# Low gate parts on GpSimd and an earlier root in a decoder step on one Trainium2 core

## The chip, the core and the metric

The kernel runs on one core of a Trainium2 chip. The engines are TensorE (PE, matrix products, with PEld its weight loads), VectorE (DVE), ScalarE (ACT), GpSimd (POOL) and SyncE (SP, which here only issues loads). They run side by side and order themselves by semaphores. The metric is the device time of one execution in microseconds. The times of the kernel before are the median of three runs, 1184.46 us (1183.52 to 1186.24).

## The reference, cut to what matters

One layer of a decoder for 256 prompt tokens and 8 sample tokens, all in float32:

```python
z = u @ w_in        # q,k,v of differential attention, q,k,v of sparse attention, indexer, gate_A, gate_B
A = differential attention:  p = softmax(q k^T / 8 + alibi) per map;  attn = p[0] - lam * p[1]
    o = attn @ v;  o = o * rsqrt(mean(o*o) + eps) * subln_g * (1 - lam_init)
B = sparse attention: index scores = sum_h w_h * relu(q_idx k_idx / 8), keep the top 64 keys per query, softmax, @ v
m = (sigmoid(gate_A) * (A @ w_a_up) + sigmoid(gate_B) * (B @ w_b_up)) @ w_out
h = layer_norm(alpha * u + m)
y = layer_norm(alpha * h + PEER(h))          # product-key retrieval over 16384 experts
```

The sample tokens also attend to 256 past keys each, in pages of a cache.

## The kernel before, in words

Tokens lie along the free axis, features on the 128 partitions. A weight tile is 128 x 1024 float32 and passes through a ring of four buffers that SP loads. A product with full precision is made of three products with a rounded 32-bit format: ScalarE copies the weights rounded (the high part), another engine subtracts this from the raw weights (the low part), and PE multiplies high by high, high by low and low by high. A weight tile so takes 24 matrix products of 264 columns.

The program has one instruction list for each engine, written out by hand; nothing reorders them, and each engine waits where its list has a wait. The stages are: 30 tiles of the combined projection (until about 101 us), the attention stage with the 16 gate tiles woven in, the two up-projections, the output projection, layer norm, the router, 128 blocks of expert inputs, and 128 blocks of expert outputs. The change lies in the attention stage.

In it PE alternates between attention products and gate tiles. Gate tile n (`gate_tile`, L1671) needs its high part (ScalarE, `gate_high`, L701) and its low part. Low parts 0 and 1 are made by GpSimd (`first_gate_low`, L523), 2 to 13 by DVE (`gate_low`, L1092), placed by hand in DVE's list; tiles 14 and 15 are plain float32 products without parts. Two buffers of high parts, two of low parts and two PSUM banks alternate, so part n + 2 waits for tile n.

Sample b's keys come through two key buffers: GpSimd issues the page loads (`load_keys`, L488) once the scores of sample b - 2 are read (`k_used`), adds the token's own key (`new_key`, L516), and PE computes `sample_scores(b)` (L1690).

Attention products go through three PSUM banks in rotation. `UNIT_ORDER` (L104) names the units; a unit uses the bank of the unit three before it, and PE's `fill` waits until that was drained. DVE's list in this stage is: index scores (L1047 to L1050), scores and row maxima of the six differential units (L1065, L1068), selection of the top keys in eight turns of MAX8 and MATCH_REPLACE8 with low parts 2 and 3 between turns (L1081, L1084), sparse masks (L1105) with parts 4 and 5, softmax of the differential maps (L1112 to L1122), part 6, the six sparse units with part 7 in the middle, and the sample's selection. ScalarE takes exponentials (L676), evacuates banks, copies gates out (`evac_gate`, L685) and high parts in.

The differential outputs are normalised by the root of their mean square. ScalarE squares them (L729), PE sums the squares in unit `rms0` (L1787), DVE scales (L1151), ScalarE takes the root (L752), DVE inverts it and spreads it over a diagonal (L1208, L1209), PE multiplies that by ones in units `spread0` and `spread1` (L1822), and DVE multiplies the outputs (L1214) and applies the gain (L1195). After gate tile 13 ScalarE applies the sigmoid to 14 gates (L717). The sample's values (`sample_values`, L1806) are multiplied then, DVE picks out each token's rows (`pick`, L1197), PE sums them (L1832), and the sample's own root follows (L778).

Of the kernel before, what the change touches and what calls it, by code (L numbers as in the profile page):

```python
# [31 lines left out]
P = 128  # L32
# [27 lines left out]
EARLY_GATES = 14  # L60
UP_AT = Z_TILES + GATE_TILES
# [53 lines left out]
def build_program(nc, x_t, weights, experts_u, experts_v, k_cache, v_cache,  # L115
                  page_table, sub_keys, params, consts, alibi, sample_bias, kv_out, y_out):
    with ExitStack() as ctx:
# [155 lines left out]
        head_w = c(2 * 8 + 8)  # L273
        wsel = c(2 * TS)
# [203 lines left out]
        def _(pool):  # L478
# [53 lines left out]
            pool.wait_ge(S["k_used"], 1)  # L532
            load_keys(2)
            first_gate_low(1)
            pool.wait_ge(S["k_used"], 2)
            load_keys(3)
            for b in range(2, TS):
                new_key(b)
                if b + 2 < TS:
                    pool.wait_ge(S["k_used"], b + 1)  # L540
                    load_keys(b + 2)
# [82 lines left out]
        def _(act):  # L624
# [33 lines left out]

            for u, unit in enumerate(SCORE_UNITS):
# [41 lines left out]
            def gate_high(n):  # L701
                raw, sem, count = ring_tile(Z_TILES + n)
                act.wait_ge(sem, count)
                if n >= 2:

                    act.wait_ge(S["tiles_done"], Z_TILES + n - 1)
                act.activation(halves_of(z_hi, n, D), raw, ACT.Copy).then_inc(S["gate_hi_made"], 1)

# [10 lines left out]
            gate_high(0)  # L719
            gate_high(1)  # L720
# [5 lines left out]
            for u in range(2):  # L726
# [3 lines left out]
                .then_inc(S["rms_square"], 1)  # L730
            next_gate(6)
# [39 lines left out]
            evac_gate(EARLY_GATES)  # L771
# [9 lines left out]
            act.activation(token_cols(diff_hi, TP, T), o_diff[:, :, TP:T], ACT.Copy).then_inc(S["diff_hi_made"], 1)  # L781
            evac_gate(EARLY_GATES + 1)
# [190 lines left out]
        def _(dve):  # L973
# [126 lines left out]
            select([(0, P), (1, P)], S["sel_prompt"], {3: 2, 6: 3})  # L1100

            for qt in range(2):
# [5 lines left out]
                gate_low(4 + qt)  # L1108
# [27 lines left out]
            gate_low(9)  # L1136
            await_unit(dve, "isum")
# [12 lines left out]
            await_unit(dve, "rms0")  # L1150
            drain_unit(dve.tensor_scalar(rms8, bank("rms0")[:, 0:8], 1.0 / P, EPS, ALU.mult, ALU.add), "rms0")  # L1151
            await_drained(dve, "rms0")
            dve.sem_inc(S["rms_recip"], 1)
# [14 lines left out]
            gate_low(13)  # L1168

# [24 lines left out]
            def rms_scale(o):  # L1194
# [1007 lines left out]
```

## Time and profile before

| | |
|---|---|
| median of three runs | 1184.46 us |
| the profiled execution | 1184.25 us, its span 1182.6 us |
| busy share of the span | PE 96%, DVE 69%, ACT 43%, POOL 35% |
| mean granted TensorE clock | 0.987 of full speed |
| the attention stage | from 101.3 to 240.3 us |

A profile names an instruction by engine and by line of the kernel, with the tiles that it writes and reads. "Idle before" is the time in which the engine did nothing just ahead of the instruction, and the name behind the arrow is what released it. PE's rows are pipelined, so the pace of a group is read from one start to the next start. The chain of waits follows the work that ended last back from the end of the program.

### The profile page before, as it was taken

What the parts mean: (1) busy time and instruction counts of PE and PEld (TensorE: products, weight loads), DVE (VectorE), ACT (ScalarE), POOL (GpSimd) and SP (SyncE); (2) the same over time, 40 slices, a digit from 0 to 9 for tenths busy, and PEclk for the clock granted to TensorE, in tenths of its full rate; (3) what the DMA queues carried; (4) which work ended last, traced back from release to release, by engine and by line L of the source; (5) the groups of instructions that cost most, each with busy time, mean ns of one, the idle gap of its engine ahead of it and who ended that gap; (6) DMA issues with size and microseconds to landing.
All of it is one profiled execution on the core that took longest, in us unless ns stands there. A gap on an engine that the chain in (4) does not pass through costs nothing.

```text
span 1182.6 us, 22893 instructions
## 1 busy us (share of the span) xinstructions
PE 1139.8 (96%) x7721; PEld 1028.1 (87%) x7721; DVE 818.8 (69%) x1833; ACT 506.4 (43%) x939; POOL 417.1 (35%) x227
## 2 busy tenths in 40 slices
PE   7999898898999999999999999999999999999997
PEld 7998677488799999999999999998888888878885
DVE  4446956446799899976666777735777678657665
ACT  4333454433434444445444444444333333334433
POOL 1002323033366677685666666662000003000000
PEclk9999889899999999999999999999999999999999
DMA  6765749244244554553444334445555558545552
GB/s 245 259 217 180 216 137 355 90 148 167 77 143 137 170 182 155 192 176 130 139 142 140 133 136 142 142 143 195 182 200 190 193 194 334 165 146 194 187 191 85
DMA packets 55829, 205.44 MB, mean 174 GB/s; under 512 B 6336, under 2 KB 6336, under 8 KB 55392
## 3 DMA queue, kind: packets, MB, share of 16 engines
q1 hardware_dynamic: 48960, 177.30, 44.2%
q0 software_dynamic: 6528, 27.20, 6.8%
q8 instruction: 24, 0.39, 0.1%
q10 hardware_dynamic: 288, 0.31, 0.1%
q14 instruction: 29, 0.24, 0.1%
HBM read 201.41 MB, written 3.38 MB: 173 GB/s over the span
## 4 chain that ended last, share of the span: by engine, by line
PE 84%; DVE 6%; POOL 4%; issue 3%; ACT 2%; DMA 0%; POOLq 0%; DVEq 0%; ACTq 0%
PE psum L2008 29%; PE psum L1949 9%; PE psum L1939 9%; PE psum L1940 9%; PE psum L1982 5%; PE psum L1611 5%; PE psum L1615 4%; PE psum L1612 4%; POOL w_lo L597 4%; DVE small L1049 1%; PE psum L1911 1%; PE psum L1853 1%; PE psum L1814 1%; PE psum L1597 1%; PE psum L1678 1%
## 5 line engine op out<-in xcount | busy, mean ns | idle before, releaser
L597 POOL TENSOR_TENSOR w_lo<-ring,w_hi 128x1024 fp32r<-128x1024 f32 x116 | 300.3, 2596 | 142.2 <-ACT w_hi L852 142.2
L1939 PE MATMUL psum<-h_hi,w_hi 128*128 128x272 f32 x1024 | 260.7, 293 | 0.0
L1940 PE MATMUL psum<-h_lo,w_hi 128*128 128x256 f32 x1024 | 254.3, 281 | 0.0
L887 ACT ACTIVATE w_hi<-ring 128x1024 fp32r<-128x1024 f32 x128 | 135.7, 1061 | 211.9 <-PE psum L2008 208.0
L852 ACT ACTIVATE w_hi<-ring 128x1024 fp32r<-128x1024 f32 x128 | 135.6, 1060 | 203.5 <-PE psum L1940 141.7
L1940 PEld LDWEIGHTS psum<-h_lo,w_hi 128*128 128x128 f32 x1024 | 192.9, 188 | 0.0
L1939 PEld LDWEIGHTS psum<-h_hi,w_hi 128*128 128x128 f32 x1024 | 192.6, 188 | 0.3 <-issue 0.2
L2008 PE MATMUL psum<-w_hi,cells_hi 128*128 128x512 f32 x512 | 158.7, 391 | 0.0
L1450 DVE TENSOR_TENSOR w_lo<-ring,w_hi 128x1024 fp32r<-128x1024 f32 x128 | 156.0, 1218 | 2.8 <-ACT w_hi L887 2.8
L2008 PE MATMUL psum<-w_hi,cells_lo 128*128 128x512 f32 x512 | 157.7, 389 | 0.0
L1949 PE MATMUL psum<-h_hi,w_lo 128*128 128x264 f32 x1024 | 146.2, 285 | 3.1 <-POOL w_lo L597 2.8
L2008 PE MATMUL psum<-w_lo,cells_hi 128*128 128x512 f32 x512 | 137.3, 389 | 0.0
L1949 PEld LDWEIGHTS psum<-h_hi,w_lo 128*128 128x128 f32 x1024 | 132.8, 188 | 4.5 <-POOL w_lo L597 4.5
L2008 PEld LDWEIGHTS psum<-w_hi,cells_lo 128*128 128x128 f32 x512 | 96.1, 188 | 20.1
L2008 PEld LDWEIGHTS psum<-w_lo,cells_hi 128*128 128x128 f32 x512 | 96.0, 188 | 20.1 <-DVE w_lo L1450 0.2
L2008 PEld LDWEIGHTS psum<-w_hi,cells_hi 128*128 128x128 f32 x512 | 95.3, 188 | 20.4 <-issue 0.8
L1441 DVE CAST cells_hi<-arena 128x256 fp32r (+1 forms) x128 | 42.2, 330 | 99.6 <-PE psum L2008 99.5
L1430 DVE TENSOR_SCALAR work<-psum,work 128x128 f32<-128x128 f32 x256 | 86.9, 401 | 0.0
L1611 PE MATMUL psum<-x_hi,z_hi 128*128 128x264 f32 x240 | 62.7, 295 | 8.6 <-DVE x_lo L984 8.6
L1476 DVE TENSOR_TENSOR arena<-psum,arena 128x256 f32<-128x256 f32 (+32 forms) x72 | 22.1, 308 | 70.4 <-ACT psum L906 70.4
L1982 PE MATMUL psum<-work 128*128 128x128 f32 x512 | 67.4, 275 | 1.0 <-ACT arena L859 1.0
L990 DVE TENSOR_TENSOR z_lo<-ring,z_hi 128x1024 fp32r<-128x1024 f32 x30 | 36.7, 1225 | 45.3 <-ACT z_hi L641 45.3
(313 smaller groups left out, 1851.9 us busy)
## 6 DMA issues: line engine op xcount, KB each, us to landing
ring<-experts_u_dram SPq DMA_DIRECT2D x128, 512.0 KB, 3.2
ring<-experts_v_dram SPq DMA_DIRECT2D x128, 512.0 KB, 3.2
ring<-weights_dram SPq DMA_DIRECT2D x78, 512.0 KB, 3.4
arena<-k_cache_dram POOLq DMA_DIRECT2D x16, 576.0 KB, 6.5
arena<-v_cache_dram POOLq DMA_DIRECT2D x16, 512.0 KB, 7.5
kv_out_dram<-arena POOLq DMA_DIRECT2D x1, 2244.0 KB, 8.7
arena<-alibi_dram POOLq DMA_DIRECT2D x1, 1664.0 KB, 9.5
xt<-x_t_dram SPq DMA_DIRECT2D x2, 528.0 KB, 5.8
```

The lines of the kernel that those rows point to most:

```text
L597: pool.tensor_tensor(halves_of(w_lo, k, D), raw, halves_of(w_hi, k, D), ALU.subtract)\
L852: act.activation(halves_of(w_hi, k, D), raw, ACT.Copy).then_inc(S["u_hi_made"], 1)
L887: act.activation(halves_of(w_hi, k, D), raw, ACT.Copy).then_inc(S["v_hi_made"], 1)
L1430: last = dve.tensor_scalar(p2[:, 4 * q + k, :], iota_near, slots[:, 1, t0 + k:t0 + k + 1], slots[:, 2, t0 + k:t0 + k + 1], ALU.is_equal, A ...
L1450: dve.tensor_tensor(halves_of(w_lo, k, D), raw, halves_of(w_hi, k, D), ALU.subtract)\
L1611: pe.matmul(out, part(hi, c, P), token_part(x_parts[0], c), start=(c == 0), stop=False)
L1612: pe.matmul(out, part(hi, c, P), token_part(x_parts[1], c), start=False, stop=False)
L1939: pe.matmul(out[:, 0:WIDE], part(hi, c, P), h_hi[:, at:at + WIDE], start=(c == 0), stop=False)
L1940: last = pe.matmul(out[:, 0:TP], part(hi, c, P), h_lo[:, at:at + TP], start=False, stop=False)
L1949: last = pe.matmul(out[:, 0:T], part(lo, c, P), token_part(h_hi, c), start=False, stop=(c == DC - 1))
L1982: last = pe.matmul(psum[:, q, k * P:(k + 1) * P], p1[:, 4 * q + k, :], p2[:, 4 * q + k, :], start=True, stop=True)
L2008: last = pe.matmul(psum[:, 2 * q + half, :], cell_part(cells, k)[:, q * P:(q + 1) * P], part(halves_of(weights, k, D), half, 512), start=( ...
```

## The change

GpSimd makes low parts 0 to 7 instead of 0 and 1, placed between its key loads; DVE's parts 2 to 7 go. ScalarE copies high parts 0 and 1 after the third and the sixth index evacuation instead of after the value tiles. PE computes gate tile 1 ahead of differential units 3 to 5, sample 5 between the differential transposes and outputs, gate 7 ahead of sparse units 3 to 5, gate 9 ahead of the sparse transposes, and gate 10 between the second transposes and their outputs. The mean squares move from behind the sample's selection to behind gate 6, the root to just behind it on ScalarE, the reciprocal and the diagonal between sparse units 2 and 3 on DVE, the spread products between the sparse transposes on PE, and their use behind the sample's selection on DVE. The gain is applied behind part 13. Gate 14 is computed behind the sample's root, next to gate 15. ScalarE takes a root of one unused value behind the first sigmoid, so that the table for roots is loaded there.

```diff
+POOL_GATES = 8
-              + [f"diff{u}" for u in range(6)] + [f"diffT{u}" for u in range(3)] + ["diff_o0", "diff_o1"]
+              + [f"diff{u}" for u in range(6)] + [f"diffT{u}" for u in range(3)] + ["diff_o0", "diff_o1", "rms0"]
               + [f"sparse{u}" for u in range(6)] + ["isum"]
-              + [f"sparseT{u}" for u in range(3)] + ["sparse_o0"] + [f"sparseT{u}" for u in range(3, 6)] + ["sparse_o1"]
-              + ["rms0", "sampT", "spread0", "spread1", "samp_diff", "samp_sparse", "samp_o", "rms2"])
+              + [f"sparseT{u}" for u in range(3)] + ["spread0", "sparse_o0", "spread1"]
+              + [f"sparseT{u}" for u in range(3, 6)] + ["sparse_o1"]
+              + ["sampT", "samp_diff", "samp_sparse", "samp_o", "rms2"])
...
@@ GpSimd @@
             def first_gate_low(n):
                 pool.wait_ge(S["gate_hi_made"], n + 1)
+                if n >= 2:
+                    pool.wait_ge(S["tiles_done"], Z_TILES + n - 1)
                 pool.tensor_tensor(gate_low_buf(n), raw, halves_of(z_hi, n, D), ALU.subtract)\
                     .then_inc(S["gate_lo_first"], 1)
...
+            def next_keys(b):
+                pool.wait_ge(S["k_used"], b - 1)
+                load_keys(b)
             new_key(0)
             new_key(1)
             first_gate_low(0)
             first_gate_low(1)
+            next_keys(2)
+            next_keys(3)
+            first_gate_low(2)
+            new_key(2)
+            first_gate_low(3)
+            next_keys(4)
+            new_key(3)
+            first_gate_low(4)
+            next_keys(5)
+            first_gate_low(5)
+            new_key(4)
+            next_keys(6)
+            new_key(5)
+            first_gate_low(6)
+            next_keys(7)
+            new_key(6)
+            first_gate_low(7)
+            new_key(7)
...
@@ ScalarE @@
                                           ACT.Relu, scale=SCALE), f"idx{u}")
+                if u in (2, 5):
+                    gate_high(u // 3)
...
-            gate_high(0)
-            gate_high(1)
             prompt_exp("diff", s_diff, 0)
...
+            act.wait_ge(S["rms_recip"], 1)
+            act.activation(rms8, rms8, ACT.Sqrt).then_inc(S["rms_root"], 1)
             next_gate(6)
             prompt_exp("sparse", s_sparse, 16, range(4))
...
             sample_exp(1)
-            act.wait_ge(S["rms_recip"], 1)
-            act.activation(rms8, rms8, ACT.Sqrt).then_inc(S["rms_root"], 1)
             next_gate(12)
             next_gate(13)
             open_gates(0, EARLY_GATES)
+            act.activation(root_warm, eps[:, 0:1], ACT.Sqrt)
...
@@ DVE @@
-            select([(0, P), (1, P)], S["sel_prompt"], {3: 2, 6: 3})
+            select([(0, P), (1, P)], S["sel_prompt"], {})
...
-                gate_low(4 + qt)
...
-            gate_low(6)
+            await_unit(dve, "rms0")
+            drain_unit(dve.tensor_scalar(rms8, bank("rms0")[:, 0:8], 1.0 / P, EPS, ALU.mult, ALU.add), "rms0")
+            await_drained(dve, "rms0")
+            dve.sem_inc(S["rms_recip"], 1)
             for u in range(3):
                 score("sparse", s_sparse, 16, u)
-            gate_low(7)
+            dve.wait_ge(S["rms_root"], 1)
+            chain(dve.reciprocal(rms8, rms8))
+            dve.tensor_tensor(rms_diag, ident.unsqueeze(1).to_broadcast([P, 8, P]),
+                              rms8.unsqueeze(2).to_broadcast([P, 8, P]), ALU.mult).then_inc(S["rms_spread"], 1)
             for u in range(3, 6):
                 score("sparse", s_sparse, 16, u)
...
             select([(2, TS)], S["sel_sample"], {4: 10})
+            for u in range(2):
+                await_unit(dve, f"spread{u}")
+                o = o_diff[:, 2 * u:2 * u + 2, 0:TP]
+                drain_unit(dve.tensor_tensor(o, o, bank(f"spread{u}").rearrange("p (j t) -> p j t", j=2), ALU.mult), f"spread{u}")
             gate_low(11)
...
             gate_low(13)
+            for u in range(2):
+                await_drained(dve, f"spread{u}")
+            rms_scale(o_diff[:, :, 0:TP])
+            dve.sem_inc(S["diff_normed"], 1)
...
@@ PE @@
             gate_tile(0)
             sample_scores(1)
+            gate_tile(1)
             diff_scores(range(3, 6))
-            gate_tile(1)
             sample_scores(2)
...
             transposes("diff", s_diff, range(3), lambda h: 2 * h)
+            sample_scores(5)
             await_drained(pe, "diffT2")
             outputs("diff", 4, P, range(2))
-            sample_scores(5)
             gate_tile(6)
+            pe.wait_ge(S["rms_square"], 1)
+            fill("rms0")
+            for n in range(8):
+                last = pe.matmul(bank("rms0")[:, n:n + 1], s_diff[:, n * P:(n + 1) * P], ones[:, 0:1], start=True, stop=True)
+            last.then_inc(S["unit_filled"], 1)
             sparse_scores(range(3))
             sample_scores(6)
+            gate_tile(7)
             sparse_scores(range(3, 6))
-            gate_tile(7)
...
+            gate_tile(9)
             pe.wait_ge(S["sparse_attn"], 2)
             transposes("sparse", s_sparse, range(3), lambda h: h)
+            spread(0)
             await_drained(pe, "sparseT2")
             outputs("sparse", 8, HD, range(1))
-            gate_tile(9)
+            spread(1)
             transposes("sparse", s_sparse, range(3, 6), lambda h: h)
+            gate_tile(10)
             await_drained(pe, "sparseT5")
             outputs("sparse", 8, HD, range(1, 2))
-            gate_tile(10)
...
             sample_values(1, "sparse")
-            gate_tile(EARLY_GATES)
...
                 .then_inc(S["unit_filled"], 1)
+            gate_tile(EARLY_GATES)
             gate_tile(EARLY_GATES + 1)
```

## Rows read from the trace of the kernel before

**Rows 1.** Stretches: length; busy PE, PEld, DVE, ACT, POOL; granted clock, DMA share, GB/s.
```profile
101.30:152.00 50.70, 44.14 (x322) 34.89 (x322) 47.93 (x104) 22.72 (x57) 21.15 (x25) 0.93 0.66 212
...
152.77:159.60 6.83, 6.14 (x21) 5.10 (x20) 0.31 (x1) 2.31 (x4) 0.00 (x0) 0.50 0.45 148
...
214.20:221.00 6.80, 4.88 (x12) 1.57 (x16) 3.39 (x7) 5.57 (x4) 0.00 (x0) 0.50 0.49 169
```

**Rows 2.** Timeline of PE, 108 to 169 us: start, duration, instruction, idle before.
```profile
108.68 0.40 PE L1694 MATMUL psum<-arena 128*32 128x257 f32 x1
...
134.69 0.38 PE L1694 MATMUL psum<-arena 128*32 128x257 f32 x1 [0.72 <-POOL arena L521]
...
152.00 2.13 PE L1714 MATMUL psum<-cst,arena 128*128 128x128 f32 x12 [1.85 <-DVE arena L1122]
...
161.82 0.39 PE L1678 MATMUL psum<-x_hi,z_hi 128*128 128x264 f32 x1
...
164.96 2.24 PE L1654 MATMUL psum<-arena 64*128 64x128 f32 x20
167.12 0.40 PE L1694 MATMUL psum<-arena 128*32 128x257 f32 x1
...
168.99 2.00 PE L1654 MATMUL psum<-arena 64*128 64x256 f32 x12
```

**Rows 3.** The chain of waits, 110 to 118 us: start, duration, what.
```profile
110.41 0.50 DVE small L1049
...
113.42 4.38 DVE small L1049
```

**Rows 4.** Timeline of DVE, 118 to 192 us.
```profile
118.28 0.69 DVE L1065 SCALAR_TENSOR_TENSOR arena<-psum,arena 128x512 f32<-128x512 f32 x1
...
126.21 0.61 DVE L1081 MAX8 small<-small 128x8 f32<-128x128 f32 x2
...
140.33 1.22 DVE L1105 TENSOR_TENSOR arena<-arena,small 128x1024 f32<-128x1024 f32 x1
...
177.50 0.25 DVE L1112 RECIPROCAL small<-small 128x16 f32<-128x16 f32 x1 [1.07 <-ACT arena L676]
...
191.75 1.21 DVE L1097 TENSOR_TENSOR wq_lo<-ring,z_hi 128x1024 fp32r<-128x1024 f32 x1
```

**Rows 5.** Timeline of POOL, 115 to 165 us.
```profile
115.12 2.37 POOL L526 TENSOR_TENSOR wq_lo<-ring,z_hi 128x1024 fp32r<-128x1024 f32 x1
...
134.22 0.20 POOL L520 COPY arena<-arena 128x8 f32<-128x8 f32 x1
...
164.43 1.00 POOL L491 DMA_DIRECT2D arena<-k_cache_dram  x1 [0.31 <-issue]
```

**Rows 6.** One line's instructions (POOL, expert stage): duration ns min/median/max.
```profile
L597 POOL TENSOR_TENSOR w_lo<-ring,w_hi x116: 2357/2384/4457, 369.1 to 803.8; 128x1024 fp32r<-128x1024 f32 x116
```

**Rows 7.** Timeline of ACT, 127 to 217 us.
```profile
127.60 1.04 ACT L707 ACTIVATE z_hi<-ring 128x1024 fp32r<-128x1024 f32 x1
...
205.90 1.28 ACT L752 ACT_TABLE_LOAD   x1
...
213.65 3.28 ACT L717 ACTIVATE arena<-arena 128x3696 f32<-128x3696 f32 x1
```

**Rows 8.** Timeline of PE, 188 to 241 us.
```profile
188.61 1.47 PE L1714 MATMUL psum<-cst,arena 128*128 128x128 f32 x12
191.66 0.66 PE L1729 MATMUL psum<-arena,work 128*64 128x256 f32 x4 [1.58 <-ACT arena L693]
...
197.26 1.95 PE L1787 MATMUL psum<-cst,arena 128*128 128x1 f32 x16
...
216.12 3.75 PE L1822 MATMUL psum<-arena,cst 128*128 128x512 f32 x4 [4.31 <-issue]
...
227.40 3.83 PE L1597 MATMUL psum<-xt,ring 128*128 128x264 f32 x16
...
240.33 0.39 PE L1849 MATMUL psum<-sparse_hi,up_hi 128*128 128x264 f32 x1 [2.54 <-DVEq L1267]
```

More of the change, by code:

```diff
@@ L273, in build_program @@
         head_w = c(2 * 8 + 8)
+        root_warm = c(1)
         wsel = c(2 * TS)
@@ L531, in _ @@
             first_gate_low(0)
-            pool.wait_ge(S["k_used"], 1)
-            load_keys(2)
             first_gate_low(1)
[L535 to L541, printed above, removed]
+            next_keys(2)
[16 more added lines that the diff above has]
+            new_key(7)
             pool.wait_ge(S["sample_scored"], 1)
@@ L657, in _, with gate_high @@
             act.activation(lam[:, 2:4], bank("wi")[:, 128:130], ACT.Exp).then_inc(S["lam_ready"], 1)
+            def gate_high(n):
+                raw, sem, count = ring_tile(Z_TILES + n)
+                act.wait_ge(sem, count)
+                if n >= 2:
+                    act.wait_ge(S["tiles_done"], Z_TILES + n - 1)
+                act.activation(halves_of(z_hi, n, D), raw, ACT.Copy).then_inc(S["gate_hi_made"], 1)
             for u, unit in enumerate(SCORE_UNITS):
@@ L699, in evac_o @@
                                           ACT.Copy), name)
[L701 to L707, printed above, removed]
             def next_gate(n):
@@ L781, in _ @@
             act.activation(token_cols(diff_hi, TP, T), o_diff[:, :, TP:T], ACT.Copy).then_inc(S["diff_hi_made"], 1)
+            evac_gate(EARLY_GATES)
             evac_gate(EARLY_GATES + 1)
@@ L1136, in _, with rms_scale @@
             gate_low(9)
+            def rms_scale(o):
+                chain(dve.tensor_scalar(o, o, par[:, P_SUBLN:P_SUBLN + 1], 1.0 - LAM_INIT, ALU.mult, ALU.mult))
             await_unit(dve, "isum")
@@ L1148, in _ @@
                     .then_inc(S["samp_max"], 1)
[L1150 to L1153, printed above, removed]
             gate_low(12)
@@ L1192, in _ @@
             chain.settle()
-            def rms_scale(o):
-                chain(dve.tensor_scalar(o, o, par[:, P_SUBLN:P_SUBLN + 1], 1.0 - LAM_INIT, ALU.mult, ALU.mult))
             def pick(n, kind, mask, heads):
@@ L1204, in pick @@
                                              ALU.mult), name)
-            dve.wait_ge(S["rms_root"], 1)
-            chain(dve.reciprocal(rms8, rms8))
-            dve.tensor_tensor(rms_diag, ident.unsqueeze(1).to_broadcast([P, 8, P]),
-                              rms8.unsqueeze(2).to_broadcast([P, 8, P]), ALU.mult).then_inc(S["rms_spread"], 1)
-            for u in range(2):
-                await_unit(dve, f"spread{u}")
-                o = o_diff[:, 2 * u:2 * u + 2, 0:TP]
-                drain_unit(dve.tensor_tensor(o, o, bank(f"spread{u}").rearrange("p (j t) -> p j t", j=2), ALU.mult), f"spread{u}")
-            for u in range(2):
-                await_drained(dve, f"spread{u}")
-            rms_scale(o_diff[:, :, 0:TP])
-            dve.sem_inc(S["diff_normed"], 1)
             pick(0, "diff", C_PAIR, 4)
@@ L1679, in gate_tile @@
                         pe.matmul(out, part(hi, c, P), token_part(x_lo, c), start=False, stop=False)
-                    if n < 2:
+                    if n < POOL_GATES:
                         pe.wait_ge(S["gate_lo_first"], n + 1)
                     else:
-                        pe.wait_ge(S["gate_lo_made"], n - 1)
+                        pe.wait_ge(S["gate_lo_made"], n - POOL_GATES + 1)
                     for c in range(DC):
@@ L1733, in outputs, with spread @@
                     last.then_inc(S["unit_filled"], 1)
+            def spread(u):
+                pe.wait_ge(S["rms_spread"], 1)
+                fill(f"spread{u}")
+                pe.matmul(bank(f"spread{u}"), ones, rms_diag[:, 4 * u:4 * u + 4, :].rearrange("p n q -> p (n q)"),
+                          start=True, stop=True).then_inc(S["unit_filled"], 1)
             sample_scores(0)
@@ L1783, in _ @@
             last.then_inc(S["sample_scored"], 1)
-            pe.wait_ge(S["rms_square"], 1)
-            fill("rms0")
-            for n in range(8):
-                last = pe.matmul(bank("rms0")[:, n:n + 1], s_diff[:, n * P:(n + 1) * P], ones[:, 0:1], start=True, stop=True)
-            last.then_inc(S["unit_filled"], 1)
             gate_tile(11)
@@ L1817, in sample_values @@
                 last.then_inc(S["unit_filled"], 1)
-            pe.wait_ge(S["rms_spread"], 1)
-            for u in range(2):
-                fill(f"spread{u}")
-                pe.matmul(bank(f"spread{u}"), ones, rms_diag[:, 4 * u:4 * u + 4, :].rearrange("p n q -> p (n q)"),
-                          start=True, stop=True).then_inc(S["unit_filled"], 1)
             sample_values(0, "diff")
             sample_values(1, "sparse")
-            gate_tile(EARLY_GATES)
             fill("samp_o")
```

1 line of the change is left out of this document (removed).

## The prediction

> **What bounds the kernel now.** I read the page first: PE is busy for 96% of the span and the DMA queues are half empty, so time can only be won where PE waits or runs at half clock. The stretches show where that is. From 101.3 to 152.0 us (differential attention, index selection) PE is busy 44.1 of 50.7 us and DVE 47.9; at 152.8 to 159.6 and at 214.2 to 221.0 TensorE was granted 0.50, the 1.2 GHz level [rows 1]. All that the change touches lies between 101.3 us and the first up-projection at 240.33 us [rows 8]; what follows keeps its order and its length, so the effect is the shift of that instant.
>
> Then I read each engine in order of time. Up to 152 us DVE sets the pace: index scores until 118.28, six score units of 1.32 us until 126.21, selection until 140.33, then masks and softmax until PE can turn the differential maps at 152.00 [rows 2, 4]. DVE's chain holds gate parts of 1.2 us each and one loss that is not arithmetic: of the index accumulations, 0.50 us each, the last but one ended only at 113.42 (2.5 us) and the last took 4.38 [rows 3], just while GpSimd made low parts 0 and 1 [rows 5]. Later the chain passes through PE, ScalarE and DVE by turns and ends in 2.54 us of idle before the up-projection [rows 8].
>
> **The change, step by step.** Times are instants of the profiled execution; a hop over a semaphore is included where a row shows it.
>
> *Step 1, to the start of selection.* Two weight copies of 1.05 us [rows 7] go between the index evacuations on ScalarE. The value tiles are evacuated 2 us later, PE's last value transpose waits for the first of their banks, and the scores of sample 0 start at about 110.1 instead of 108.68 [rows 2]. PE's new order is sample 0, three units, gate 0, sample 1, gate 1, then units 3 to 5. From rows 2: a sample takes 1.87 (167.12 to 168.99), three narrow units 2.16 (164.96 to 167.12), a gate tile 3.14 (161.82 to 164.96). So units 3 to 5 begin at 110.1 + 1.87 + 2.16 + 3.14 + 1.9 + 3.14 = 122.3; DVE has the first about 1.1 later (estimate: 0.7 for the unit and a hop of 0.4) and three at 1.32 end at 127.3, against 126.21: **+1.1**. That hides the port: GpSimd's parts 0 and 1 now come sooner, still during the index sums, and hold DVE for some 4.5 of the 5.9 us lost before; DVE alone would be through at 125.
>
> *Step 2, to the differential transposes.* Selection loses parts 2 and 3: 140.33 - 126.21 = 14.1 less two at about 1.15 is 11.8. What follows took 11.7 (140.33 to 152.00) with parts 4 and 5; without them 9.3. DVE alone would be ready at 127.3 + 11.8 + 9.3 = 148.4, a gain of 3.6. But GpSimd's parts 4 and 5 fall into the two-input operations after selection. One takes 2.36 us undisturbed and up to 4.46 [rows 6], and rows 3 show DVE held for its length; two cost 4.3, so 152.7: nothing is left.
>
> GpSimd and PE are later still, and this is the step on which the forecast rests. The key of sample 2 is now added behind low part 2, which waits for the weight copy behind all sixteen exponentials: 127.3, exponentials 1.05, gate copy and weight copy 1.35 [rows 7], part 2.5, new key and hop 0.5 (134.22 to 134.69) [rows 2, 5] gives sample 2 at 132.7. PE has nothing from 124.3 to there; 4.31 us of idle before 216.12 [rows 8] left TensorE at half clock until 221.0 [rows 1]. So sample 2 takes 3.8 and ends at 136.5, gate 2 takes 4.3 (between 3.14 and double) and ends at 140.8. Sample 3 waits for the loads of sample 4's keys, which GpSimd issues first: sample 5's scores ended at 161.82, the first of two issues began at 163.12 and the second ended at 165.43 [rows 2, 5], so 3.6, and that ends at about the same instant as gate 2. Sample 3 ends at 142.7, gate 3 at 145.9. Sample 4 needs part 5 done: gate 3, then copies 1.4, issue of the next loads until 148.3 (part 4 until 144.8 and those 3.6 us stand before), DVE's own operation until 149.1, part 5 until 151.4, key 0.5: 151.9. Gate 5 ends 5.0 later at 157.0, against transposes at 152.00: **+5.0**. Bounds: 153.8 with PE at full clock and no holds, 161 with half clock once more in sample 4 and gate 5.
>
> *The rule on the port.* The Trainium skill, SBUF — State Buffer, section Who interferes with whom, says that a DVE instruction with two SBUF inputs and a GpSimd instruction that reads SBUF exclude each other for a whole instruction, and that the first to issue wins. The 4.38 us row outlasts one GpSimd instruction: two loads were issued just ahead of it. By the rule DVE ends at 148.4 + 2 x 2.4 = 153.2, by that row at up to 156; both stay under 157.0, so the sum holds, and by both the faster rival below loses what it rests on.
>
> *Step 3, to the sparse scores.* Transposes 1.47 [rows 8], sample 5 in the shadow of ScalarE's copies 1.87, outputs 2.5 (152.00 to 161.82 ran mostly at half clock [rows 1]: 9.8 less twice 1.47 and 1.87 leaves 5.0, halved), gate 6 3.14 and the mean squares 1.95, moved here [rows 8]: 10.9, so 167.9 against 164.96: **+3.0**, bounds 164 and 172.
>
> *Step 4, to the sparse reciprocals* (177.50, that is 12.5 after the scores begin [rows 4]). Gate 7 now stands before units 3 to 5: 2.16 + 1.87 + 3.14 + 1.1 + 3 x 1.32 = 12.2 for the last maximum. ScalarE takes the root first (an estimated 0.75 until DVE has scaled the squares, load and root 1.5), gate copies 1.35, and a load back to the exponential, 1.28 as the row of a load has it [rows 7]: first exponential at 4.95, unit 3 after its maximum by 10.7, gate 7's copies 1.35, two units 2.0: 14.05, so 182.0: **+1.5** more. DVE's reciprocal and spread of the roots (1.4) replace part 7 here.
>
> *The rule on tables.* The Trainium skill, ScalarE: Activation LUTs, section Table sets: the hidden batching unit, has exp and sqrt in different sets at about 5.3 us for a pair of loads, and advises against alternating them; this change alternates. By its figure the pair costs an estimated 2.7 more than by this row, 2.1 of them ahead of the last exponential, and the time would be an estimated 1191.6; I go by the row.
>
> *Step 5, to the second sparse transposes* (188.61 [rows 8]). Their first bank now holds the spread product 0, which DVE reads only after the sample selection. From reciprocal to the end of that selection is 14.25 (177.50 to 191.75 [rows 4]), the product 0.7, a hop 0.2: 197.1, **+8.5** in all. PE runs out of work at about 192.7 (part 9, now waited for ahead of the first transposes, is done by 186.8; then the rest of gate 9, transposes, two spread products and outputs, an estimated 5.9): 4.4 us idle, where gate 9 used to fill.
>
> *Step 6, to the end of gate 13* (211.81: 216.12 less 4.31 [rows 8]). The same work from 188.61 to 197.26 took 8.65 with 1.58 of waiting that gate 10 now covers: 7.1. Gate 11 to gate 13 took 12.6 (199.21 to 211.81). So 216.8; after 4.4 us idle I expect half clock as in rows 1 (6.8 us of it, part of them idle, so 0 to 2.5), taken 0.8, since gate 11 had some before as well: 217.6, **+5.8**.
>
> *Step 7, to the up-projection.* Gain: the spread (3.75 from 216.12) is gone and the sample products of 7.5 (to 227.40) start 1.4 after gate 13. Loss: gate 14 no longer stands behind them. The sample rows of the second product wait for ScalarE: copy 0.4, load 1.28, sigmoids 3.28, load and warm root 1.5, four copies of 1.0 [rows 7], then DVE 1.2 and 0.7: 12.9 after gate 13, while PE is through at 9.0. From there as before: 227.40 to 240.33 is 12.9, at the expected half clock 2.0 more. Together 27.8 after gate 13, against 28.5: 217.6 + 27.8 = 245.4, **+5.1**. A root without its table load is off the path: gates 14 and 15 stand behind it.
>
> The sum: 1184.25 (its span of 1182.6 and 1.65 around it) + 5.1 = 1189.35 for a profiled execution; the median of the runs stands 0.2 above the one profiled: **1189.5 us**.
>
> **Rivals.** *Full clock and free ports.* If the idle stretches cost no clock and GpSimd meets no lock, the lower bounds add: transposes at 153.8, scores at 164.7, gate 13 at 213.6, the up-projection 25.8 on, at 239.4: 1183.5; with part of the clock's cost kept, up to 1187. For it: DVE has spare room in step 2. Against: rows 1 show half clock after each idle of this length.
>
> *Faster.* DVE's freed time reaches PE. The place is PE's wait before 152.00; the point is gate 5's end, which must fall to 149 or earlier, so low part 2 must be done some 7 us before I expect. Then transposes come at 148.5 and scores at 159.4; the other steps as above end at 236.9, 1181, and with TensorE never slowed at 1178. For it: DVE is busy 47.9 of 50.7 us and loses six gate parts. Against: the queue of new keys behind low parts.
>
> *Much slower.* Half clock also catches sample 4, gate 5 and the first outputs: +4 in step 2, +2 in step 3: 1193 to 1197.
>
> **How the numbers follow.** Forecast (1187 to 1192) 0.52; full clock 0.20; faster 0.12; much slower 0.16. About 0.2%, 2.4 us, can be told from no change. The first and last give slower 0.68; full clock is mostly no change, 0.20; faster 0.12. The range 1182.5 to 1195.5 leaves out the better half of the faster case and the tail of the slow one.
>
> **What would show it.** Step 1: fourth score unit near 123.4. Step 2: PE idle from 124 to 132 and a half-clock stretch behind it; DVE two-input operations of 3 us or more beside GpSimd's parts 4 and 5; transposes after 155. Step 4: two table loads around the first sparse exponential. Step 5: 4 us of idle before the second sparse transposes, released by DVE's spread product. Step 7: idle between the sample products and their owners' sums. The prediction is wrong if sample 2 starts before 129 or the up-projection before 242.

## The result, and the profile after

The changed kernel takes **1195.28 us** (median of five runs, 1192.29 to 1196.23) beside 1184.18 of the kernel before (1183.52 to 1186.24): ratio 1.0085, interval [1.0066, 1.0104]. A second comparison on the chip gave 1193.1 beside 1183.7, ratio 1.0089 [1.0069, 1.0108]. The forecast was 1189.5, slower by 5; it is slower by 9 to 11. The median lies 0.2 inside the upper end of the range that was given, 1195.5, and above the 1187 to 1192 of the forecast itself. The profiled execution took 1192.59, its span 1190.7, against 1184.25 and 1182.6: 8.3 more.

The stretches of the changed kernel first (columns as in [rows 1]): the whole early part, then five of the six stretches at half clock up to the up-projection (the sixth is 238.5 to 242.0).

```profile
101.50:158.96 57.46, 42.88 (x323) 32.64 (x323) 43.98 (x99) 21.06 (x55) 28.61 (x27) 0.88 0.53 178
125.93:136.17 10.24, 3.64 (x19) 1.38 (x19) 9.79 (x41) 4.62 (x12) 4.91 (x4) 0.50 0.19 62
143.00:146.41 3.41, 3.24 (x18) 1.32 (x18) 3.34 (x3) 0.00 (x0) 2.34 (x2) 0.50 0.61 219
170.30:177.13 6.83, 6.83 (x36) 3.80 (x35) 5.28 (x8) 6.60 (x23) 0.32 (x2) 0.50 0.15 61
201.02:207.85 6.83, 5.92 (x27) 5.92 (x28) 2.59 (x4) 1.79 (x3) 1.45 (x2) 0.50 0.40 147
224.92:228.33 3.41, 3.15 (x16) 0.80 (x20) 0.73 (x4) 3.39 (x2) 0.00 (x0) 0.50 0.80 279
```

Against [rows 1] the part up to the differential transposes is 6.8 us longer (57.5 against 50.7), and yet DVE and PE are both less busy in it: DVE 43.98 (was 47.93) and PE 42.88 (was 44.14). Low parts 2 to 5, the four of the six that DVE made in this stretch, did leave it; what grew is time in which PE waits. The timeline of PE in the changed kernel says for whom (start, duration, instruction, idle before).

```profile
109.38 0.66 PE L1682 MATMUL psum<-cst,arena 128*128 128x128 f32 x4 [0.77 <-ACT work L696]
...
122.13 2.00 PE L1671 MATMUL psum<-arena 64*128 64x256 f32 x12
132.53 0.61 PE L1711 MATMUL psum<-arena 128*32 128x257 f32 x1 [8.40 <-POOL arena L524]
...
143.17 0.61 PE L1711 MATMUL psum<-arena 128*32 128x257 f32 x1 [3.86 <-POOL arena L524]
...
154.04 0.38 PE L1711 MATMUL psum<-arena 128*32 128x257 f32 x1 [1.31 <-POOL arena L524]
...
158.96 1.47 PE L1731 MATMUL psum<-cst,arena 128*128 128x128 f32 x12
...
167.88 1.84 PE L1781 MATMUL psum<-cst,arena 128*128 128x1 f32 x16
169.65 3.59 PE L1671 MATMUL psum<-arena 64*128 64x128 f32 x20
173.17 0.63 PE L1711 MATMUL psum<-arena 128*32 128x257 f32 x1
...
201.93 2.82 PE L1731 MATMUL psum<-cst,arena 128*128 128x128 f32 x12 [3.96 <-DVE arena L1172]
...
225.18 8.62 PE L1839 MATMUL psum<-arena,work 128*32 128x512 f32 x64 [2.19 <-DVE small L1213]
...
236.39 1.06 PE L1851 MATMUL psum<-cst,work 128*128 128x8 f32 x8 [1.60 <-DVE work L1230]
...
250.11 0.39 PE L1869 MATMUL psum<-sparse_hi,up_hi 128*128 128x264 f32 x1 [2.54 <-DVEq L1284]
```

L1711 begins a sample's scores and L524 is the copy of its new key: three waits of 13.6 us together, all for GpSimd, where the kernel before had 0.72 at sample 3 [rows 2] and 1.09 at sample 4. The transposes come at 158.96 without any wait, so DVE, which released them in [rows 2], has been done for long (its last operation ended at 150.8). GpSimd's timeline of the same kernel shows what they stand behind:

```profile
129.78 2.34 POOL L531 TENSOR_TENSOR z_lo<-ring,z_hi 128x1024 fp32r<-128x1024 f32 x1 [6.97 <-ACT z_hi L683]
...
132.21 0.18 POOL L524 COPY arena<-arena 128x1 f32<-128x1 f32 x1
...
137.41 2.15 POOL L494 DMA_DIRECT2D arena<-k_cache_dram  x2 [2.72 <-issue]
139.56 1.27 POOL L523 COPY arena<-arena 128x8 f32<-128x8 f32 x1
140.78 2.25 POOL L524 COPY arena<-arena 128x1 f32<-128x1 f32 x1
143.00 2.34 POOL L531 TENSOR_TENSOR z_lo<-ring,z_hi 128x1024 fp32r<-128x1024 f32 x1
...
151.27 2.36 POOL L531 TENSOR_TENSOR wq_lo<-ring,z_hi 128x1024 fp32r<-128x1024 f32 x1 [1.23 <-ACT z_hi L683]
```

And DVE's timeline beside it:

```profile
138.77 0.89 DVE L1107 TENSOR_SCALAR small<-small 128x128 f32<-128x128 f32 x2
139.58 3.41 DVE L1124 TENSOR_TENSOR arena<-arena,small 128x1024 f32<-128x1024 f32 x2
...
143.18 2.19 DVE L1134 TENSOR_SCALAR small<-small 128x8 f32<-128x8 f32 x1
...
149.59 1.23 DVE L1140 TENSOR_TENSOR arena<-arena 128x1024 f32<-128x1024 f32 x1
```

One column is copied in 0.18 us at 132.21 and in 2.25 at 140.78, the second time under DVE's mask sums; then DVE's turn to be held: eight columns in 2.19 under low part 4 (0.23 in the kernel before). The eight-fold selection between 127.26 and 138.8 is not held at all beside low parts 2 and 3.

### The profile page after: what moved, and what is told of

The parts are those of the page before. It is cut to its first block, busy times and chain, and to the rows that moved or that the text cites. A ratio compares the mean times of both kernels' runs of the same rounds, so it can differ in the third digit from the quotient of the medians.

```text
span 1190.7 us, 22896 instructions
## 1 busy us (share of the span) xinstructions
PE 1139.4 (96%) x7721; PEld 1025.8 (86%) x7721; DVE 812.3 (68%) x1827; ACT 507.0 (43%) x941; POOL 430.1 (36%) x233
## 4 chain that ended last, share of the span: by engine, by line
PE 85%; POOL 5%; issue 3%; DVE 3%; ACT 2%; DMA 0%; POOLq 0%; DVEq 0%; ACTq 0%
PE psum L2028 29%; PE psum L1969 9%; PE psum L1959 9%; PE psum L1960 8%; PE psum L2002 5%; PE psum L1628 5%; PE psum L1632 4%; PE psum L1629 4%; POOL w_lo L615 4%; PE psum L1714 1%; PE psum L1695 1%; PE psum L1931 1%; PE psum L1614 1%; PE psum L1696 1%; PE psum L1873 1%
## 5 line engine op out<-in xcount | busy, mean ns | idle before, releaser
L1493 DVE TENSOR_TENSOR arena<-psum,arena 128x256 f32<-128x256 f32 (+32 forms) x72 | 22.1, 308 | 70.1 <-ACT psum L925 70.1
```

## The experiments

Eleven kernels ran beside the kernel before, the last of them the changed kernel once more; they ran on several chips, so it is the ratio that compares them. The instants are starts in PE's timeline of the profiled execution, "end of gate 13" its last product. The row of the kernel before is that of the first comparison. The two profiles of the changed kernel show how far one execution's instants can be trusted: up to sparse scores they agree within 0.3, at the end of gate 13 and at the up-projection they differ by 2.5 and 2.05.

| kernel | median us | ratio to before | sample 0 | transposes | end of gate 13 | up-projection |
|---|---|---|---|---|---|---|
| before | 1184.18 | 1 | 108.68 | 152.00 | 211.81 | 240.33 |
| changed | 1195.28 | 1.0085 [1.0066, 1.0104] | 109.97 | 158.96 | 223.00 | 250.11 |
| changed, second time | 1193.1 | 1.0089 [1.0069, 1.0108] | 110.14 | 159.22 | 220.49 | 248.06 |
| low parts alone | 1194.43 | 1.0078 [1.0059, 1.0097] | 111.25 | 160.32 | 220.80 | 249.31 |
| roots alone | 1185.74 | 1.0004 [0.9988, 1.0021] | 108.66 | 152.01 | 217.47 | 239.59 |
| changed, keys first | 1186.57 | 1.0013 [0.9998, 1.0028] | 110.29 | 151.33 | 214.95 | 243.68 |
| changed, spread behind | 1189.10 | 1.0033 [1.0021, 1.0045] | 111.83 | 160.86 | 217.28 | 246.04 |
| changed, gate 14 back | 1191.30 | 1.0062 [1.0040, 1.0084] | 110.44 | 159.48 | 222.13 | 244.26 |
| changed, idles filled | 1191.68 | 1.0061 [1.0038, 1.0084] | 110.86 | 159.98 | 219.69 | 248.44 |
| three mended | 1176.98 | 0.9934 [0.9910, 0.9958] | 111.93 | 152.84 | 210.59 | 234.41 |
| no low parts | 1178.90 | 0.9949 [0.9932, 0.9967] | 109.88 | 153.17 | 209.84 | 233.66 |
| changed, key 3 ahead | 1194.76 | 1.0092 [1.0074, 1.0111] | 109.80 | 159.05 | 221.00 | 249.79 |
| three mended, gate 1 back | 1172.78 | 0.9902 [0.9885, 0.9919] | 110.32 | 148.50 | 206.48 | 230.23 |

**One part at a time.** The low parts alone, with the two earlier high parts and gate 1 ahead of units 3 to 5, on the kernel before:

```diff
-                    if n < 2:
+                    if n < POOL_GATES:
...
-            select([(0, P), (1, P)], S["sel_prompt"], {3: 2, 6: 3})
+            select([(0, P), (1, P)], S["sel_prompt"], {})
```

> The kernel before with the first part of the change alone: low parts 0 to 7 on GpSimd between the key loads, the two high parts in the index evacuations, gate 1 ahead of units 3 to 5; roots, spread products and gate 14 stay where they were. Theory A (the loss is TensorE idle behind GpSimd's queue of keys and low parts, and the half clock that follows each idle): the differential turns begin near 158.5, as in the changed kernel (158.96), against 152.00, and the whole is 1190 to 1193, which is most of the loss. Rival B (the moved roots and spread products carry the loss): the turns may be late, but the slack behind them takes it up, and the whole is 1183 to 1187. Rival C (gate 14 behind the last root carries it): the same 1183 to 1187, and the stretch from gate 13 to the up-projection as before (28.5).

Measured: 1194.43, ratio 1.0078; sample 2 waits the same 8.40 for L522's copy, sample 3 3.67, sample 4 1.31; transposes at 160.32. Theory A: this part alone makes the loss, and B and C fall as its carriers. The time lies above the 1190 to 1193 that theory A gave; sample 0 came 1.3 later than in the changed kernel.

The second part alone (mean squares, root, spread products and the order of PE; parts stay on DVE, gate 14 where it was):

```diff
-              + [f"sparseT{u}" for u in range(3)] + ["sparse_o0"] + [f"sparseT{u}" for u in range(3, 6)] + ["sparse_o1"]
-              + ["rms0", "sampT", "spread0", "spread1", "samp_diff", "samp_sparse", "samp_o", "rms2"])
+              + [f"sparseT{u}" for u in range(3)] + ["spread0", "sparse_o0", "spread1"]
+              + [f"sparseT{u}" for u in range(3, 6)] + ["sparse_o1"]
+              + ["sampT", "samp_diff", "samp_sparse", "samp_o", "rms2"])
```

> The kernel before with the second part alone: mean squares behind gate 6, the root there, the spread units between the sparse turns, gates 7, 9 and 10 and sample 5 in the changed order; the low parts stay on VectorE and gate 14 where it was. Theory A: the first stage is as before (differential turns near 152), the second sparse turns wait 3 to 4 us for the spread product that frees their bank, the last VectorE work before the up-projection is 2 to 3 us shorter, and the whole is 1184 to 1188. Rival B: 1189 to 1193 from this part alone.

Measured: 1185.74, ratio 1.0004. PE's timeline of this kernel:

```profile
195.25 2.82 PE L1716 MATMUL psum<-cst,arena 128*128 128x128 f32 x12 [3.96 <-DVE arena L1157]
...
219.65 7.08 PE L1824 MATMUL psum<-arena,work 128*32 128x512 f32 x64 [2.19 <-DVE small L1198]
...
239.59 0.39 PE L1854 MATMUL psum<-sparse_hi,up_hi 128*128 128x264 f32 x1 [2.54 <-DVEq L1269]
```

The bank wait is there (3.96), and what it costs comes back behind gate 13: 22.1 to the up-projection in place of 28.5, since the sample products no longer wait for the spread products as in [rows 8]. A wash, as theory A had it.

**The order of GpSimd's queue.** The changed kernel with new keys ahead of low parts:

```diff
             next_keys(3)
-            first_gate_low(2)
             new_key(2)
-            first_gate_low(3)
-            next_keys(4)
+            first_gate_low(2)
             new_key(3)
+            first_gate_low(3)
+            next_keys(4)
             first_gate_low(4)
             next_keys(5)
-            first_gate_low(5)
             new_key(4)
+            first_gate_low(5)
             next_keys(6)
```

> The changed kernel with the new-key copies of samples 2 to 5 ahead of the low part that they stood behind. Theory A: sample 2 begins 126 to 128 (132.53 in the changed kernel), the idle of 8.40 before it falls under 4, sample 3 no longer waits 3.86, the differential turns begin 153 to 155, and the whole is 1186 to 1190. Rival D (the shared cost is that GpSimd and VectorE hold each other up, whatever the order): the copies are held up somewhere else, the turns begin 157 or later, and the whole stays 1191 to 1195.

Measured: 1186.57, ratio 1.0013 [0.9998, 1.0028]. PE's timeline of this kernel:

```profile
124.38 0.41 PE L1711 MATMUL psum<-arena 128*32 128x257 f32 x1
...
130.16 0.56 PE L1695 MATMUL psum<-x_hi,z_hi 128*128 128x264 f32 x1 [3.83 <-ACT z_hi L683]
...
151.33 1.53 PE L1731 MATMUL psum<-cst,arena 128*128 128x128 f32 x12 [1.02 <-DVE arena L1140]
```

Sample 2 follows its units without a wait, 8.15 us earlier, and the transposes come 7.6 earlier, better than theory A expected and 0.7 ahead of the kernel before. PE now waits for DVE there. So the order of the queue decided: rival D falls.

The smallest form of it, one pair exchanged:

```diff
-            next_keys(4)
             new_key(3)
+            next_keys(4)
             first_gate_low(4)
```

> The changed kernel with one pair of GpSimd steps exchanged: the new key of sample 3 ahead of the load of key 4, so that it no longer falls behind two DMA issues into the stretch of VectorE's mask sums. Theory A: its two copies take 0.2 each in place of 1.27 and 2.25, sample 3 follows gate 2 without the wait of 3.86 and begins near 139.3 in place of 143.17, the half clock of 143.0 to 146.4 goes, and the differential turns begin 154 to 156 in place of 158.96: 1189 to 1192. Rival M (low part 4 is the next thing late, by as much): gate 4 waits 3 to 4 us, the turns stay at 158 to 159, and the whole is 1194 to 1196.

Measured: 1194.76, ratio 1.0092: nothing won, rival M. GpSimd's timeline of this kernel:

```profile
134.60 0.19 POOL L524 COPY arena<-arena 128x1 f32<-128x1 f32 x1
137.16 2.15 POOL L494 DMA_DIRECT2D arena<-k_cache_dram  x2 [2.37 <-issue]
140.53 4.53 POOL L531 TENSOR_TENSOR z_lo<-ring,z_hi 128x1024 fp32r<-128x1024 f32 x1 [1.21 <-ACT z_hi L683]
...
149.94 2.24 POOL L524 COPY arena<-arena 128x1 f32<-128x1 f32 x1
```

And its PE:

```profile
152.32 0.60 PE L1711 MATMUL psum<-arena 128*32 128x257 f32 x1 [5.33 <-POOL arena L524]
```

Sample 3 came at 138.99 without a wait, as theory A said. But now low part 4 is what falls into the mask sums (4.53 in place of 2.34), the key of sample 4 into the softmax (2.24), and sample 4 waits 5.33 in place of 1.31. In both orders that keep sample 2 8 us late, some step of GpSimd's queue met DVE's mask sums or softmax.

**The bank, gate 14, the clock.** The changed kernel with both spread units behind the second sparse transposes:

```diff
-              + [f"sparseT{u}" for u in range(3)] + ["spread0", "sparse_o0", "spread1"]
-              + [f"sparseT{u}" for u in range(3, 6)] + ["sparse_o1"]
+              + [f"sparseT{u}" for u in range(3)] + ["sparse_o0"]
+              + [f"sparseT{u}" for u in range(3, 6)] + ["spread0", "sparse_o1", "spread1"]
...
-            spread(0)
             await_drained(pe, "sparseT2")
             outputs("sparse", 8, HD, range(1))
-            spread(1)
             transposes("sparse", s_sparse, range(3, 6), lambda h: h)
             gate_tile(10)
+            spread(0)
             await_drained(pe, "sparseT5")
             outputs("sparse", 8, HD, range(1, 2))
+            spread(1)
```

> The changed kernel with the two spread units behind the second sparse turns (units, banks and TensorE order), so that no sparse turn waits for a spread product. Theory A: the idle of 3.96 before the second turns goes, the half clock behind it (201 to 208) goes with it or moves, and the up-projection begins 3 to 6 earlier: 1187 to 1190. Rival E (that idle hides the sample selection on VectorE, which ends later than it anyway): TensorE waits for the selection instead, and the whole is within 1 us of the changed kernel.

Measured: 1189.10, ratio 1.0033. The second transposes begin at 197.02 with no wait, and from the first transposes to the end of gate 13 it is 56.4 in place of 64.0 (61.3 in the changed kernel's second profile). Theory A; rival E falls.

The changed kernel with gate 14 back behind the sample values (and on ScalarE its evacuation in its old place):

```diff
             sample_values(1, "sparse")
+            gate_tile(EARLY_GATES)
...
-            gate_tile(EARLY_GATES)
             gate_tile(EARLY_GATES + 1)
```

> The changed kernel with gate tile 14 and its evacuation back in their old places (behind the sample values). Theory G (the moved tile is a third, separate loss: with it, TensorE waits 1.60 for the picked sample rows and runs both f32 tiles at the end): from the end of gate 13 to the up-projection 22 to 23, as in the kernel with the moved roots alone (22.1), against 27.1; the up-projection begins 4 to 5 earlier and the whole is 1189 to 1192. Rival H (the f32 tile only trades places: what it leaves behind the last root it takes ahead of it): the stretch stays 26 to 28 and the whole 1193 to 1196.

Measured: 1191.30, ratio 1.0062. From gate 13 to the up-projection 22.1 in place of 27.1 (27.6 in the second profile), as theory G had it: the products of gate 14 stand where PE otherwise waits 1.60 at L1851. The stretch shows it; the two ratios to before overlap.

The changed kernel with products that nothing uses (dummies) in three idles of PE:

```diff
+            keep_busy(4, 7)
             sample_scores(2)
...
+            keep_busy(4, 3)
             sample_scores(3)
...
             spread(1)
+            keep_busy(4, 3)
             transposes("sparse", s_sparse, range(3, 6), lambda h: h)
```

> The changed kernel with dummy products into a spare bank in front of sample 2 (7), sample 3 (3) and the second sparse turns (3): TensorE works through the stretches in which it idles (8.40, 3.86 and 3.96), and nothing waits for them. Theory A: the granted clock stays full behind them; sample 2 and sample 3 take 1.95 each in place of 3.65 and 3.51, gate 10 3.2 in place of 4.7, so the up-projection begins 3 to 6 earlier: 1189 to 1192. Rival I (the half clock costs nothing, because the idle that follows it shrinks by as much): the stretches change, but the up-projection is within 1.5 of 250.1 and the whole 1193 to 1197.

Measured: 1191.68, ratio 1.0061. Sample 3 began at 142.62 and took 1.9 in place of 3.5, gate 10 3.2 in place of 4.7. The seven dummies ended 2.19 before sample 2, which still ran mostly at half clock, and sample 4 now waits 2.91 and has the half clock of 154.5 to 157.9 in its place: the half clock moved to another idle. The up-projection begins at 248.44, and the changed kernel has 250.11 in one profile and 248.06 in the other; the two ratios overlap. So neither theory A nor rival I is decided: that the half clock behind these three idles costs the whole program anything is not shown. With keys first the up-projection begins at 243.68, and the ratio lies below that of the changed kernel, clear of both intervals.

**Together.** The changed kernel with keys first, spread behind and gate 14 back; and the kernel before with the roots, spread behind, and no low part moved (both edits as above):

> The changed kernel with three edits: the new keys of samples 2 to 5 ahead of the low parts, the spread units behind the second sparse turns, gate 14 back behind the sample values. Theory J (the three losses add up, each in a stretch of its own): turns near 151.3, 56.4 from there to the end of gate 13, 22.1 to the up-projection, which begins near 230 against 240.3 before: 1174 to 1178. Rival K (VectorE's chain of selection and sample scores becomes the bound when TensorE no longer waits): the up-projection begins 236 to 240 and the whole is 1180 to 1186.

> The kernel before with the moved roots and with the spread units behind the second sparse turns; the low parts stay on VectorE and gate 14 stays in its old place. Theory J, with low parts on GpSimd worth nothing: turns at 152.0, then 56.4 and 22.1, the up-projection near 230.5: 1174 to 1178, equal to the kernel with three edits within 1 us. Rival L (low parts on GpSimd do shorten VectorE's way between the turns and gate 13, where VectorE then carries 4, 6 and 7 again): 2 to 5 us slower than the kernel with three edits.

Measured: 1176.98 (0.9934) and 1178.90 (0.9949). The three losses do add up: 1.0085 less 0.0072, 0.0052 and 0.0023, the gains of the three edits one by one, is 0.9938, and 0.9934 was measured. Theory J by the time, 1174 to 1178, though the up-projection begins at 234.41 and not near 230 (sample 0 came 2.0 later than in the changed kernel); rival K falls. The kernel without low parts is 1.9 slower, between theory J's 1 and rival L's 2 to 5, and the intervals overlap: a gain of the low parts on GpSimd is not shown in this order. Their kernel has transposes at 152.84, released by DVE as before, and 3.83 us without work for PE ahead of gate 2.

Last, that kernel with gate 1 back behind units 3 to 5, and the changed kernel once more:

```diff
-            gate_tile(1)
             diff_scores(range(3, 6))
+            gate_tile(1)
             sample_scores(2)
```

> The kernel with three edits, and gate 1 back behind units 3 to 5. Theory N (gate 1 ahead of the units delays VectorE's selection by 3 and leaves TensorE 3.8 us without work in front of gate 2): the units begin near 120, the wait of 3.83 in front of gate 2 falls under 1, VectorE's differential softmax ends 2 to 3 earlier and so do the turns (149.5 to 150.5): 1173 to 1175. Rival O (the exponentials on ScalarE, not the order of the units, set the turns): the turns stay at 151 to 153, and the whole is within 1 of 1177.

> The changed kernel itself once more, beside the others on the same chip: 1192 to 1196 by every theory; the ratio to before tells whether the 1.0085 of the first comparison repeats.

Measured: **1172.78, ratio 0.9902 [0.9885, 0.9919]**, faster than both kernels; and 1193.1, ratio 1.0089. PE's timeline of the first:

```profile
119.35 2.19 PE L1671 MATMUL psum<-arena 64*128 64x256 f32 x12
...
127.53 0.36 PE L1695 MATMUL psum<-x_hi,z_hi 128*128 128x264 f32 x1 [0.98 <-ACT z_hi L683]
...
148.50 1.53 PE L1731 MATMUL psum<-cst,arena 128*128 128x128 f32 x12 [2.62 <-DVE arena L1140]
...
230.23 0.39 PE L1869 MATMUL psum<-sparse_hi,up_hi 128*128 128x264 f32 x1 [2.54 <-DVEq L1284]
```

Theory N, a little better than its ranges: the hole ahead of gate 2 shrinks from 3.83 to 0.98, DVE's selection starts at 124.95 (127.26 in the changed kernel, 129.22 with three edits), and the transposes come at 148.50, 3.5 ahead of the kernel before; 4.3 ahead of the kernel with three edits, of which 1.6 is that kernel's later sample 0. By the ratios alone the two touch, [0.9885, 0.9919] and [0.9910, 0.9958]. The interval lies below that of the kernel without low parts [0.9932, 0.9967]: the gain of moving the low parts, with the two high parts earlier, is there, some 0.5%, in this order. What the earlier high parts do by themselves was not run.

## Why the prediction was right, and where its sum was short

The mechanism of the loss was right: PE stands idle behind GpSimd's queue of keys and low parts, with sample 2 within 0.2 us of its instant, and the order of that queue takes the loss away. The size was short, and that the median still lies inside the range is in part luck: it is a time of the much slower rival, which had 0.16. The term that failed can be named. Predicted and measured instants in the two profiles of the changed kernel, and how much each stretch was longer than predicted:

| step | predicted | measured | stretch longer by | second profile | longer by |
|---|---|---|---|---|---|
| 1, selection starts | 127.3 | 127.26 | 0.0 | 127.44 | +0.1 |
| 2, sample 2 starts | 132.7 | 132.53 | -0.1 | 132.71 | -0.1 |
| 2, sample 3 ends | 142.7 | 146.7 | +4.2 | 146.8 | +4.1 |
| 2, differential transposes | 157.0 | 158.96 | -2.0 | 159.22 | -1.9 |
| 3, sparse scores | 167.9 | 169.65 | -0.2 | 169.91 | -0.2 |
| 4, sparse reciprocals | 182.0 | 186.96 | +3.2 | 185.61 | +1.6 |
| 5, second sparse transposes | 197.1 | 201.93 | -0.1 | 200.59 | -0.1 |
| 6, gate 13 ends | 217.6 | 223.00 | +0.6 | 220.49 | -0.6 |
| 7, up-projection | 245.4 | 250.11 | -0.7 | 248.06 | -0.2 |

The up-projection came 9.8 late where 5.1 were forecast. Of that, 1.7 is regained behind it (940.6 us to the end of the span against 942.3): before, its first products fell into a half-clock stretch, 241.5 to 245.0. That leaves 8.1 of span. In the second profile it came 7.7 late and nothing is regained (942.2): its first products ran at half clock too. The prediction let what follows keep its length.

*Step 1* held to a tenth. Gate 1 ahead of the units cost more than the 1.1 counted there: the last experiment took it back, selection started at 124.95, and the transposes came some 2.7 us earlier.

*Step 2* failed at sample 3. The prediction let the copies of its key follow the loads at once, "that ends at about the same instant as gate 2". They took 3.5 us under DVE's mask sums; then sample 3 found the clock at half, another 1.6. It had worked out what GpSimd does to DVE and not what DVE does to GpSimd's small copies, though the trace of before holds that row:

```profile
142.68 2.25 POOL L521 COPY arena<-arena 128x1 f32<-128x1 f32 x1
```

There sample 4 waited for it, 1.09 us:

```profile
145.07 0.38 PE L1694 MATMUL psum<-arena 128*32 128x257 f32 x1 [1.09 <-POOL arena L521]
```

Half of the miss came back by the transposes. The sum let low part 5 wait 1.8, behind GpSimd's issues and an operation of DVE, after ScalarE's copy for it; here it began at 151.27, 0.09 behind that copy, with DVE done at 150.8. Sample 4 and gate 5 then took 4.9, as in the sum (5.0).

*The rule on the port* (the Trainium skill, SBUF — State Buffer, Who interferes with whom) holds in this trace for the copy: a mask sum has two inputs, it went first, and the copy took 2.25. DVE was held as well, 2.19 for eight columns, but that operation has one array as input and a scalar for each partition; that the rule as drawn on there covers it is not shown. The prediction's sum for DVE by that rule, 153.2, was high: the softmax ended at 150.8, for DVE lost 2.4 and not 4.8 (2.0 at the eight columns, 0.5 at the two operations ahead of the mask sums, 0.89 in place of 0.43). No two-input operation of DVE took 3 us or more beside parts 4 and 5, a sign that the prediction had named: part 4 held the eight columns, and part 5 began behind DVE's last operation.

*Steps 3 and 5 to 7* held within 0.7 each, the bank wait of 4.4 (3.96) among them. In step 7 the terms up to the sample rows of the second product add up to 12.4 and not 12.9; they took 13.4 (223.00 to 236.39). The experiments add what the sum could not say: with low parts and gate 14 in their old places the earlier root gives 0.5% without the bank wait (no low parts, 0.9949) and nothing with it (roots alone, 1.0004), so the bank took back what the root gave. Gate 14 lengthened its stretch by 5.0.

*Step 4* was mis-sized by the clock. The sparse scores took 3.5 in place of 2.2 and sample 6 3.6 in place of 1.9, at 0.50 from 170.30 to 177.13, together 3.0 (1.6 in the second profile, whose half clock ends at 174.3); gate 7 and units 3 to 5 stand behind them, and ScalarE waited 5.71 for the next exponentials. The prediction looked for half clock only behind idles, and here PE had worked on since 154.04. Its terms up to the first exponential add up to 4.88 and not 4.95, and nothing hangs on that: it came 3.1 behind the scores. The rule on tables (the Trainium skill, ScalarE: Activation LUTs, Table sets: the hidden batching unit) would have added 2.1. ScalarE's timeline of the changed kernel has the two loads:

```profile
166.86 1.28 ACT L750 ACT_TABLE_LOAD   x1
170.02 0.21 ACT L750 ACTIVATE small<-small 128x8 f32<-128x8 f32 x1 [1.88 <-DVEq L1145]
...
171.47 1.28 ACT L704 ACT_TABLE_LOAD   x1
172.76 0.40 ACT L704 ACTIVATE arena<-arena,small 128x128 f32<-128x128 f32 x1
```

They took 1.28 each, and ScalarE took the first one while it waited for the root's input, so the measurement decides against that price.

*The rivals.* Full clock is out. The faster one named its point well: gate 5's end at 149 or earlier. It ends at 150.3 with keys first, and at 145.9 in the fastest kernel, which has gate 1 back as well. The much slower one had the right size (1193 to 1197) by the wrong place: sample 4 and gate 5 ran at full clock, sample 3 and the sparse scores did not.

## What to carry to other kernels

When work moves to an engine that also feeds another one, write down its queue as a list and put each small step that releases the bound engine ahead of the long ones: here the change costs 0.85% in one order of that queue and nothing clear of noise in another (1.0013), and with gate 1 back, the spread units behind and gate 14 in its old place the moved parts gain some 0.5%. A tiny instruction with a long duration in the trace of before, beside the same one short, marks a hold; ask what will stand behind it after the change. A unit put into a rotation of three banks hands its reader's delay to the unit three places on.

Take two profiles of one kernel before you read a difference between kernels from single instants: here they lie up to 2.5 us apart.

## What was not expected of the hardware

In the kernel before the mean squares run at 197.26 and 0.50 is granted from 200.56; in the changed kernel at 167.88, and from 170.30. Twelve of the thirteen profiles show a half-clock stretch that starts 0.6 to 2.0 us after these sixteen products end, with PE busy all the way. The exception is the kernel with key 3 ahead (mean squares 167.97 to 169.81). A stretch of the kernel with gate 1 back, whose mean squares ended at 159.31 (columns as in [rows 1]):

```profile
160.81:164.21 3.40, 3.40 (x20) 1.43 (x18) 3.30 (x6) 3.37 (x12) 0.00 (x0) 0.50 0.08 29
```

And of the exception:

```profile
169.80:176.60 6.80, 6.80 (x62) 5.42 (x62) 5.45 (x9) 6.46 (x23) 0.32 (x2) 1.00 0.25 83
```

No run here took the mean squares away, so that they are the cause is not shown. In three profiles (low parts alone, spread behind, three mended) another such stretch, from about 104 to 111, delayed sample 0 by 1.3 to 2.0 us against the changed kernel; the single executions of before, 1180.62 to 1188.87 over 29 runs of one comparison, spread by as much as some of the effects here, so only the ratios decide.
